# Spreading in a PEER layer: comparison of i1 and weighing by the coefficient, four two-scalar operations in place of two broadcast ones

## The edit

The comparison with i1 (`is_equal`) and the multiplication by the coefficient were two `tensor_tensor` operations over four tokens (128x256 each), the second waiting for the first. They become four `tensor_scalar` operations, one for each token (128x64), which compare with one scalar for each partition and multiply by another. The `settle` between them falls away. This happens in each of the 128 batches.

```diff
                         if not by_scalar(k):
                             did(v.tensor_tensor(hot2[:, k % 2], iota.unsqueeze(1).broadcast_to([P, 4, NK]),
                                                 lists[:, 1, t:t + 4].unsqueeze(2).broadcast_to([P, 4, NK]), ALU.is_equal))
-                        at1 = iota[:, NH1 * half:NH1 * (half + 1)].unsqueeze(1).broadcast_to([P, 4, NH1])
-                        did(v.tensor_tensor(hot1[:, k % 2], at1, lists[:, 0, t:t + 4].unsqueeze(2).broadcast_to([P, 4, NH1]),
-                                            ALU.is_equal))
-                        settle()
-                        v.tensor_tensor(hot1[:, k % 2], hot1[:, k % 2],
-                                        lists[:, 2, t:t + 4].unsqueeze(2).broadcast_to([P, 4, NH1]), ALU.mult).then_inc(s_hot1, 1)
+                        at1 = iota[:, NH1 * half:NH1 * (half + 1)]
+                        for i in range(4):
+                            ins = v.tensor_scalar(hot1[:, k % 2, i, :], at1, lists[:, 0, t + i:t + i + 1],
+                                                  lists[:, 2, t + i:t + i + 1], ALU.is_equal, ALU.mult)
+                        ins.then_inc(s_hot1, 1)
```

## The program it belongs to

```python
def _peer(xt, p):
    ...
    eid = jnp.take_along_axis(cid, sel, axis=-1).reshape(t, PEER_HEADS * PEER_TOPK)   # i1 * 128 + i2
    gate = jax.nn.softmax(best, axis=-1).reshape(t, PEER_HEADS * PEER_TOPK)
    u = p['peer_u'][eid]
    act = jax.nn.gelu(jnp.einsum('tkd,td->tk', u, xt).astype(F32), approximate=False)
    coef = (gate * act).astype(xt.dtype)
    return jnp.einsum('tk,tkd->td', coef, p['peer_v'][eid])
```

## The kernel as it stood

| | |
|---|---|
| time, median of 3 runs | 4134.37 us (4132.97 to 4136.99) |
| the profiled execution's own time, and its span | 4139.16 us, 4137.4 us |
| TensorE busy | 3304.9 us, 80% |
| VectorE busy | 2639.8 us, 64% |
| ScalarE busy | 619.1 us, 15% |
| GpSimd busy | 1474.0 us, 36% |
| mean DMA rate over the span | 318 GB/s |
| share of the chain that ended last: PE, DMA, DVE, POOL | 13%, 11%, 9%, 8% |

### Profiler output for the unedited kernel

The page is one execution under the profiler, slowest core; times in us unless marked ns, Lnnn a source line. Parts: engine busy times, 40 slices in busy tenths (PEclk is TensorE's granted clock), DMA queues, the critical chain, the costliest instruction groups (busy, mean ns, idle before and its releaser), DMA issues. The chain is left out here.

```text
span 4137.4 us, 32028 instructions
## 1 busy us (share of the span) xinstructions
PE 3304.9 (80%) x12191; PEld 2049.3 (50%) x12191; DVE 2639.8 (64%) x3815; ACT 619.1 (15%) x1530; POOL 1474.0 (36%) x868
## 2 busy tenths in 40 slices
PE   8989999988657988889998591114899986899990
PEld 6478874864343333467753371113544446544430
DVE  1350001658997665554567689998767779856668
ACT  2430000112223222100000101223200014200010
POOL 0000000015546555243456336884233222322236
PEclk9989999999779988899998795555799985799995
DMA  5334444459989999899989778996599988899999
GB/s 197 109 115 159 146 160 144 133 226 379 365 310 369 418 417 418 310 349 367 359 336 413 291 295 320 408 413 282 235 419 422 423 357 285 321 424 423 423 423 373
DMA packets 326939, 1317.33 MB, mean 318 GB/s; under 512 B 19541, under 2 KB 155382, under 8 KB 197634
## 3 DMA queue, kind: packets, MB, share of 16 engines
q0 software_dynamic: 124416, 939.58, 56.1%
q1 hardware_dynamic: 201582, 375.35, 25.0%
q10 hardware_dynamic: 788, 0.36, 0.0%
HBM read 1308.38 MB, written 6.83 MB: 318 GB/s over the span
## 5 line engine op out<-in xcount | busy, mean ns | idle before, releaser
L295 POOL DMA_INDIRECT area<-in_peer_u_dram,area x544 | 947.4, 1741 | 1913.3 <-DVE area L1660 882.7
L312 DVE CUSTOM_DVE_ANT_0 area<-area 128x2048 f32<-128x2048 f32 x544 | 1229.7, 2288 | 289.9 <-DMA area<-in_peer_u_dram,area 285.5
L1924 PE MATMUL PS<-area 128*128 128x512 f32 x2048 | 879.3, 592 | 0.0
L318 DVE SCALAR_TENSOR_TENSOR area<-area 128x2048 f32<-128x2048 f32 x288 | 677.0, 2351 | 210.1 <-DMA area<-in_peer_v_dram,area 187.0
L295 POOL DMA_INDIRECT area<-in_peer_v_dram,area x288 | 483.9, 1680 | 674.8 <-DVE area L318 557.4
L1924 PEld LDWEIGHTS PS<-area 128*128 128x128 f32 x2048 | 389.1, 190 | 489.8 <-issue 489.8
L1910 PE MATMUL PS<-area 128*128 128x64 f32 x1024 | 243.0, 425 | 337.3 <-issue 236.2
L1252 PE MATMUL PS<-area 128*128 128x256 f32 (+1 forms) x2048 | 476.9, 395 | 5.0 <-DVE area L1286 5.0
L1252 PEld LDWEIGHTS PS<-area 128*128 128x128 f32 x2048 | 392.1, 192 | 87.5 <-DVE area L1286 5.9
L1910 PEld LDWEIGHTS PS<-area 128*128 128x128 f32 x1024 | 225.8, 329 | 355.6 <-issue 265.3
L1309 DVE TENSOR_TENSOR area<-area,PS 128x256 f32<-128x256 f32 (+1 forms) x32 | 14.0, 437 | 461.8 <-PE PS L1262 461.8
(11 more groups left out here) (311 smaller groups left out, 2707.3 us busy)
## 6 DMA issues: line engine op xcount, KB each, us to landing
area<-in_peer_v_dram SPq DMA_DIRECT2D x128, 1024.0 KB, 9.1
area<-in_w_in_dram SPq DMA_DIRECT2D x56, 2048.0 KB, 8.3
area<-in_w_out_dram SPq DMA_DIRECT2D x16, 2048.0 KB, 11.9
area<-in_peer_wq_dram SPq DMA_DIRECT2D x16, 2048.0 KB, 9.4
area<-in_w_att_up_dram SPq DMA_DIRECT2D x16, 1024.0 KB, 5.3
area<-in_w_lru_up_dram SPq DMA_DIRECT2D x16, 1024.0 KB, 7.9
area<-in_peer_u_dram,area POOLq DMA_INDIRECT x544, 10.3
area<-in_x_prompt_dram SPq DMA_DIRECT2D x8, 1024.0 KB, 7.2
```

The source lines that it names most:

```text
L295: g_.indirect_dma_start(ring[SLOT[c]], None, io[("peer_u", "peer_v")[table]][0], bass.IndirectOffsetOnAxis(ap=slot_col(eid0, eid1, tb, j), ...
L312: v.tensor_tensor_reduce(row, row, Xn[(0, 1, 0, 0, 1)[tb]], 1.0, 0.0, ALU.mult, ALU.add, act).then_inc(s_used, 1)
L318: v.scalar_tensor_tensor(dst, row, act, dst, ALU.mult, ALU.add).then_inc(s_used, 1)
L1924: ins = pe.matmul(PS[:, 4 * b + q, :], spread[i // 32][:, i % 32, P * b:P * (b + 1)], vrows[n % 3][:, 512 * q:512 * (q + 1)], start=False, ...
```

## A guess before measuring

Spreading was taken as bound by gathers in its first stretch, TensorE and ScalarE in its second, VectorE in its third; 9 us in the third plus 0.5 and 0.5 us gave 4134 + 10 = 4144 us, range 4137 to 4152 us.

## On the chip

About level: a run takes 0.19% more time than it did.

| | before | after |
|---|---|---|
| median of 12 runs each, us | 4133.78 (4129.79 to 4139.51) | 4142.16 (4136.92 to 4147.05) |
| ratio, 95% interval | | 1.0019 [1.0011, 1.0026] |
| span of the profiled execution, us | 4137.4 | 4135.1 |
| VectorE busy, us | 2639.8 | 2656.2 |

The kernel became 8.4 us slower (4142.16 - 4133.78); the interval of the ratio is 4.5 to 10.7 us. The two profiled executions are no measure of that: the one of after was the fastest of its 12 runs, and its first batch of spreading began at 2520.47 us against 2527.10 us before, 6.6 us earlier, in work that the change does not touch. So the traces are compared stretch by stretch, each from its own start.

A forecast was written before the change was run, and what follows sets the result against it.

The forecast's parts named there:

- third stretch: Spreading, batches 64 to 127: VectorE busy 166.14 of 170 us and setting the pace; forecast 64 x 0.14 = 9 us slower.
- VectorE sets the pace in the third stretch, the gathers in the first: Spreading: VectorE busy 166.14 of 170 us in its last 64 batches; DMA engines at 416 GB/s limit its first 32.
- first stretch: Spreading, batches 0 to 31, beside four gathered rows each: 4.5 us more VectorE work, nearly covered by room, 0.5 us counted.
- Four operations with two scalars are dearer than two broadcast ones: Each spreading batch: four 128x64 operations cost 0.93 us, against 0.80 us for the two broadcast operations with their wait.
- By 0.13 to 0.14 us a batch, from 0.23 us for one: Each spreading batch gets 0.13 to 0.14 us dearer; one narrow operation costs 0.33 - 0.10 = 0.23 us, four 0.93 us.
- 0.5 us in the first stretch, 0.5 us in the second: Spreading: 0.5 us beyond VectorE's room beside the gathers, another 0.5 us in batches already late after routing work.
- The sum, 4144 us or 10 us more: Whole kernel: 4134 + 10 = 4144 us; chance 0.58 for slower by over 0.2%, 0.34 for within 0.2%.
- The other side: Scalar reads overlap, four operations cost 0.60 us a batch, giving 4121 us; faster by over 0.2% had chance 0.08.
- second stretch: Middle part of spreading: TensorE and ScalarE alternate, VectorE mostly waits; 0.5 us from batches late after routing work.

## Review

### Why the prediction was right, and which term was off

The change made the kernel 8.4 us slower. The main cause, shown by runs that took the scalars away: the scalars that a `tensor_scalar` reads from SBUF cost VectorE about 0.06 us each. With two scalars four operations of 128x64 took 0.89 us from start to start, with one scalar 0.65 us, with none 0.41 us; the two broadcast operations that they replace took 0.80 us with the wait between them. In the third stretch of spreading VectorE sets the pace, so 64 batches pay 64 x 0.09 to 0.10 us there, 5.8 to 6.4 us; the trace has 6.2 us (174.8 to 181.0 us). With the change in that stretch alone the kernel took 4139.11 us against 4133.07 us before, 6.0 us more (ratio 1.0011 [1.0002, 1.0020]), and the stretch 5.9 us more in the trace.

Point by point:

- *VectorE sets the pace in the third stretch, the gathers in the first.* Right. With the change in the first stretch alone the time was that of before (ratio 0.9998 [0.9989, 1.0007]): VectorE waited for gathered rows 3.5 us instead of 9.4 us between 2560 and 2830 us, and the stretch was no longer (from TensorE's first spreading matmul to VectorE's start of batch 32 it took 324.6 us, against 327.8 and 324.5 us in two traces with the old form there).
- *Four operations with two scalars are dearer than two broadcast ones, because reading the scalars costs more than the halved passes save.* Right, and the runs with constants show it.
- *By 0.13 to 0.14 us a batch, from 0.23 us for one.* This is the term that was mis-sized. The 0.23 us was put together from the 0.33 us that an operation on 256 columns took to its successor, less the difference of two durations, at 256 and at 64 columns. The operation itself takes 0.22 us from start to start, four take 0.89 us, and the difference to before is 0.09 to 0.10 us. A hundredth of a microsecond in one operation is 0.04 us in the batch, a third of what was forecast as the difference of two larger numbers. The third stretch lost 5.9 and 6.2 us in two traces, not 9.
- *0.5 us in the first stretch, 0.5 us in the second.* The first: nothing that can be measured. The second, from VectorE's start of batch 32 to TensorE's L1918: 80.51 us before (2857.03 to 2937.54), 81.32 us after (2845.75 to 2927.07), so 0.8 us. The traces of the two kernels with the change in the first or in the third stretch alone, which have the old form here, gave 80.53 us each, so the 0.8 us is clear of their scatter.
- *The sum, 4144 us or 10 us more.* Measured 8.4 us more, 4.5 to 10.7 us by the interval. What the traces account for is 5.9 + 0.8 = 6.7 us to 6.2 + 0.8 = 7.0 us; the 1.4 to 1.7 us left lie inside the interval, and no run was made for them. So the sum came nearer to the measured time than its largest term did to its stretch (9 against 6 us), and that part is luck. The ratio of 1.0019 also lies just inside 0.2%, which the forecast held less likely than more than 0.2%; its interval reaches to both sides.
- *The other side: the scalar reads overlap with the operation before and four cost 0.60 us.* The reads are not hidden: each one lengthens the distance to the next operation, not only the operation. Without any scalar four cost 0.41 us, less than the 0.60 us of that argument (its 0.15 us for one was 0.10 us), and that kernel, which leaves out the real indices and coefficients, took 4109.12 us.

The account of one batch can be made from the runs. An operation over 256 columns costs 0.34 to 0.35 us from start to start when nothing stands between it and the next (VectorE before: L2053 at 3501.26 us, its successor at 3501.61 us) and 0.45 us with the wait (L2050 at 3500.81 us, L2053 at 3501.26 us): 0.80 us. Four narrow ones without scalars cost 0.41 us. One pass in place of two, no wait, and fewer nanoseconds for a column saved 0.39 us together, and eight scalars at 0.06 us took 0.48 us back.

One more way to explain the price would be that an operation that reads scalars loses the quicker pace for a column. Rows of the traces speak against it. With two scalars from SBUF, 256 columns took 0.33 us from start to start (VectorE before: L738 at 1121.91 us, L741 at 1122.24 us) and 64 columns take 0.22 us in the changed kernel, which is 0.6 ns for a column. `tensor_tensor` needs 0.60 us for 512 columns (L2047 at 3502.02 us after, its successor at 3502.62 us) and 0.34 us for 256, which is 1.0 ns. So the price is one for each scalar and not one for each column. The kernel before even held the price of one scalar at the slower pace:

```profile
1122.57 0.48 DVE L744 SCALAR_TENSOR_TENSOR area<-area 128x256 f32<-128x256 f32 x1
1122.97 0.24 DVE L748 SCALAR_TENSOR_TENSOR area<-area 128x32 f32<-128x32 f32 x1
```

L744 reads two tensors and one scalar, and its successor starts 0.40 us after it, 0.06 us more than the 0.34 us of two tensors alone.

The Trainium skill, Vector Engine (DVE) Microarchitecture Reference, section "Measured stream behaviour on trn2", paragraph "Rate slope and fixed cost", gives about 75 ns an instruction after overlap and 1.0417 ns a column at the single rate. By that an operation over 256 columns costs 0.34 us, an estimate from the page's figures, and the trace agrees with 0.34 us. The Trainium skill, VectorE: DVE Perf Modes, in its section on the perf-mode tier table, has `tensor_scalar` on 4-byte SBUF data at twice the single rate and `tensor_tensor` at the single rate. At twice the rate 64 columns cost 0.075 + 0.033 = 0.11 us, an estimate from the two pages; the run with constants measured 0.10 us, so it agrees, and what comes on top of it in the changed kernel is what the scalars cost.

### What to carry to other kernels

Before two wide operations become four with a scalar each from SBUF, count the scalars: here each cost 0.06 us, so an operation of 128x64 with two of them cost 0.22 us, of which 0.12 us were scalars. At this width, splitting by token paid for itself only where at most one scalar was read (4122.93 us with one, 4109.12 us with none, both in kernels that leave real values out). And ask which stretch the engine paces: the same dearer code cost nothing that could be measured where gathers set the pace, and its whole price where VectorE did. When a forecast is the small difference of two sums, take the price of one operation from start to start in the very form, or say that the difference is only known to a few hundredths.

### What the runs showed of the hardware

- A scalar operand from SBUF lengthens the distance from one VectorE operation to the next by 0.06 us, and the second costs as much as the first: 0.10, 0.16 and 0.22 us for 128x64 with none, one and two. It is a price for each scalar and not for each column: with two scalars 256 columns took 0.33 us and 64 columns 0.22 us, 0.6 ns a column.
- A wait on VectorE's own result between two dependent operations costs it 0.11 us here: 0.45 us with it, 0.34 us without. No run tells the wait from the dependence.
- With constants in place of both scalars the third stretch took 156.0 us, 9.75 us for four batches. In the second stretch, where ScalarE and TensorE set the pace, TensorE's pairs of batches start 4.82 us apart (before: 2862.80 and 2867.62 us in the chain of waits), 9.64 us for four. So a still cheaper `hot1` would gain little more: 16 x (9.75 - 9.64) = 1.8 us in the third stretch, an estimate from these two distances.
